# Hybrid decoder step on eight cores: conversions in halves, a fourth weight slot in the first pass, kept rows' x from the input, new rows' outputs later, own banks for sample sums

## The chip, the cores and the metric

The kernel runs on the 8 cores of one Trainium2 chip, the same program on each, with no traffic between them. The time is the device time of the slowest core in microseconds (us), as the median of several runs. Each core has TensorE (PE, matrix products into eight PSUM banks `pb0` to `pb7`), VectorE (DVE), ScalarE (ACT), GpSimd (POOL) and SyncE (SP), and sixteen DMA engines. Here GpSimd issues the DMAs that cast float32 to bf16 on the way, and SyncE all that do not cast.

## The reference

One layer of a decoder trunk over 16,384 prompt tokens with 16 learned meta tokens ahead of them, and over 128 sample sequences of 8 new tokens each, with caches. For each token:

```python
qa, ka, va, hq, hf, hi, hg, ga, gb = split_columns(x @ w_in_l)
o_attn = sliding-window (128) attention, 16 heads, 4 kv heads, meta tokens always visible, sinks
q, k, v, log_f = hgrn_gates(hq, hf, hi, lb)          # f = lb + (1 - lb) * sigmoid(hf)
o_hg = gated linear recurrence, 8 heads with 128 x 128 states (chunks of 64 in the prompt)
o_hg = rms_norm(o_hg) * silu(hg)
merged = sigmoid(ga) * o_attn + sigmoid(gb) * o_hg
x = layer_norm(ALPHA * x + merged @ w_out_l)
x = layer_norm(ALPHA * x + (gelu(conv3(u)) * val) @ w_down_l)      # u, val = split(x @ w_up_l)
```

Outputs are the new x of prompt and samples, the keys and values of meta tokens, last window and new sample tokens, and the final states. Weights are float32 in memory; the kernel multiplies in bf16.

## The kernel before, in words

Each core takes 2048 prompt tokens (four macro stages `st` = 1 to 4 of 512 tokens), 16 sample sequences (128 rows), and ahead of them a stage 0 of 640 columns: 512 tokens before the core's own, of which the last 128 (row block 3) are carried on as "kept rows", and the 128 sample rows (row block 4). Stage 0 computes gates, keys, values, attention and recurrence for its rows. The rest of their layer is done later: block 3 rides in stage 1 (`EXTRA`, `HOST`), block 4 in stage 3.

The weights are cut in 34 units of 128 x 4096 (1 MB in bf16): F0 to F3 (forget gate and recurrence query, two heads each), KV, Q0 and Q1, HI0 and HI1, HG, GB, GA (gates, two units each), O (2), UP (11), DN (6). Every stage passes through its units in a fixed order: stage 0 F0, F1, KV, F2, F3, Q0, Q1, HI0, HI1; stage 1 F0, F1, KV, F2, F3, Q0, Q1, HI0, HI1, GA0, GA1, HG0 and so on. Three buffers `wbuf` take them in turn (`SLOT`, NWB = 3). At the step of unit i the load of unit i + 2 is issued. It waits until TensorE is done with unit i - 1, whose buffer it takes, and until that unit's store to memory has landed.

A unit's first use is a casting load by GpSimd from the float32 `W` (L1547; the set `CAST`: nine units in stage 0, the others in stage 1). SyncE stores the cast unit to `Wb` (L1689), and later uses are SyncE's plain loads from there (L1651). Five of the UP units are instead converted from memory to memory by GpSimd, one DMA of the whole unit each (L1586, `CONVERT`), at the steps F2, F3, Q0, Q1 and HI0 of stage 1, each after TensorE is done with the unit before.

The order of all the work is one list, `ORDER`, written by hand by `step_order()`. Each engine's program walks that list and picks the kinds of step that it has something to do for, so a step's place in the list is its place in every engine's queue. Queues run strictly in order, and waits are on semaphores. PSUM banks come from rings: `fill(ring, ...)` takes the ring's next bank and waits until the last user's result was read. Projections use ring D (banks 0 to 2), scores ring C (3 and 4), most others ring M (5 to 7).

Steps that matter here:

- `hf`, `hq` (head h): products for forget gate and query; ScalarE takes the tanh (L994, L1003).
- `lna`, `lnb`: ScalarE's logarithm (L1011), VectorE's running sum (L1275), two exponentials (L1015, L1016), and VectorE's products up to `keT` (L1310), with casts on GpSimd (L1593 to L1596). `lna` of head h waits for `keT` of head h - 2. `ket` is TensorE's transpose of `keT`.
- `kd`, `kvm`, `kv`: keys, the meta tokens' keys and values, values. ScalarE copies the meta row into `kv32` (L1038), SyncE writes it out (`metakv`, wait at L1708), and row block 4 goes into the same `kv32` (L1053) and out (`kvs`).
- `keepx`: SyncE writes x of blocks 3 and 4 to memory (`kx`, L1713); `bringx` in stages 1 and 3: SyncE reads it back (L1733) for the block's GA product.
- `keep`: SyncE writes seven tensors of stage 0 to memory at the end of stage 1's F3, and `load_norms` follows at Q0 (L1668, L1670).
- `sats`, `sata`: sample scores with exponentials (L1141), sample sums.

Stage 0's buffers overlay those of the later stages, with unused room (`gap0`) between them.

## Time and profile before

| | |
|---|---|
| median of 3 runs | 1513.87 us (1511.97 to 1516.35) |
| the profiled execution | 1508.19 us, its span on the slowest core 1507.1 us |
| spans of the eight cores | 1487.2 to 1507.1 us |
| busy: PE, DVE, ACT, POOL | 84%, 65%, 49%, 12% of the span |
| DMA | 247.54 MB, mean 164 GB/s |
| casting weight loads (29, 1024 KB each) | 12.3 us to landing, median |
| weight loads from `Wb` (116) | 5.3 us |
| whole-unit conversions (5) | 17.6 us |
| reads of `kx` (2, 256 KB each) | 9.3 us |

The slowest core's trace is the one shown. Every time in it counts from the start of its span. A line such as `PE pb L647 <- DMA sb_wbuf<-Wb` says that TensorE's instruction of line 647 waited for the DMA that fills `wbuf` from `Wb`. In a timeline the brackets at the end of a line give how long the engine was idle before it and what ended that.

### The profile page before, as it was taken

Reading aid. Unit: us, or ns where it says so; the run is one execution under the profiler, and the core shown is the slowest. Engines: PE = TensorE matmul, PEld = TensorE weight load, DVE = VectorE, ACT = ScalarE, POOL = GpSimd, SP = SyncE. Lnnn points to the kernel's source line nnn. Section 1 sums busy time; section 2 is a strip of 40 time slices with the busy share of each in tenths; the row PEclk is TensorE's granted clock in tenths of the full one; section 3 lists DMA queues with packets and bytes.
Section 4 is the critical chain, followed back from the end, with each engine's and each line's share of the span. In section 5 each row is a group of like instructions: output and inputs, shape, how many; then the busy total and the mean of one; then the engine's idle time right before and its main releaser. Section 6 shows DMA issues by size and latency. Waiting matters only on the chain.

```text
span 1507.1 us, 27009 instructions; the slowest of 8 cores (1487.2 to 1507.1 us)
## 1 busy us (share of the span) xinstructions
PE 1271.2 (84%) x8436; PEld 632.0 (42%) x8436; DVE 973.4 (65%) x1954; ACT 732.9 (49%) x1322; POOL 187.5 (12%) x230
## 2 busy tenths in 40 slices
PE   3657693799799999897888999987999998977996
PEld 2433441344344444443444444443555444433442
DVE  1544553267656567788588576777686676786745
ACT  1554643474355445753555447734665346634530
POOL 1230112010000022030333220000000220000001
PEclk9888887799999999999999999999999998997998
DMA  9799299948468898355587544233334329242443
GB/s 172 142 223 207 87 145 211 196 100 237 144 171 200 217 224 240 127 197 168 197 269 207 189 161 144 108 126 129 140 113 149 137 102 231 100 141 98 167 141 112
DMA packets 67517, 247.54 MB, mean 164 GB/s; under 512 B 10242, under 2 KB 31874, under 8 KB 44882
## 3 DMA queue, kind: packets, MB, share of 16 engines
q1 hardware_dynamic: 54706, 201.92, 40.3%
q0 software_dynamic: 12672, 43.88, 19.4%
q8 instruction: 73, 1.20, 0.3%
q14 instruction: 66, 0.54, 0.1%
HBM read 237.34 MB, written 61.50 MB: 198 GB/s over the span
## 4 chain that ended last, share of the span: by engine, by line
PE 53%; DMA 15%; DVE 14%; issue 8%; ACT 5%; SPq 3%; POOL 1%; DVEq 1%; ACTq 0%; POOLq 0%
PE pb L640 28%; PE pb L647 13%; PE pb L966 6%; DMA sb_wbuf<-Wb 6%; DMA sb_wbuf<-W 3%; DMA ss_xmT<-xmT 2%; DMA Wb<-sb_wbuf 2%; DVE sb_stat L1242 2%; SPq L1689 1%; SPq L1670 1%; DMA sp_kb<-kx 1%; DVE sp_x L1435 1%; PE pb L657 1%; ACT sb_tg L1079 1%; DVE sp_x L1249 1%
## 5 line engine op out<-in xcount | busy, mean ns | idle before, releaser
L640 PE MATMUL pb<-sp_ke,sb_wbuf 128*128 128x512 bf16 x1408 | 321.0, 382 | 3.5 <-ACT sp_ke L1184 1.4
L640 PEld LDWEIGHTS pb<-sp_ke,sb_wbuf 128*128 128x128 bf16 x1408 | 134.5, 98 | 155.1 <-issue 10.1
L647 PE MATMUL pb<-sb_wbuf,sb_xTb 128*128 128x512 bf16 (+1 forms) x576 | 135.6, 387 | 27.0 <-DMA sb_wbuf<-Wb 27.0
L647 PE MATMUL pb<-sb_wbuf,sp_xTb 128*128 128x512 bf16 (+1 forms) x576 | 134.7, 382 | 9.4 <-DVE sp_bufA L1445 7.8
L1204 ACT ACTIVATE sp_rg<-pb 128x512 f32<-128x512 f32 x88 | 52.6, 598 | 137.1 <-PE pb L640 129.7
L1350 DVE TENSOR_TENSOR sb_xe<-sb_xe,sb_masks 128x512 bf16<-128x512 bf16 x136 | 55.3, 422 | 98.8 <-ACT sb_xe L1110 96.4
L647 PE MATMUL pb<-sb_wbuf,sp_kb 128*128 128x512 bf16 x352 | 91.8, 409 | 22.4 <-ACT sp_kb L1165 11.1
L1079 ACT ACTIVATE sb_tg<-pb 128x512 f32<-128x512 f32 x108 | 64.3, 596 | 90.6 <-PE pb L647 84.5
L640 PE MATMUL pb<-sb_xTb,sb_wbuf 128*128 128x512 bf16 x416 | 102.2, 402 | 6.8 <-DMA sb_wbuf<-Wb 5.1
L966 PE MATMUL pb<-sb_wbuf,sb_xe 128*128 128x512 bf16 x448 | 99.3, 379 | 4.9 <-DMA sb_wbuf<-W 3.3
L640 PE MATMUL pb<-sp_xTb,sb_wbuf 128*128 128x512 bf16 x416 | 94.0, 379 | 1.4 <-DVE sb_xe L1491 1.4
L647 PEld LDWEIGHTS pb<-sb_wbuf,sb_xTb 128*128 128x128 bf16 x576 | 56.2, 103 | 86.4 <-issue 34.7
L1484 DVE SCALAR_TENSOR_TENSOR sp_rg<-sp_rg,sb_cw 128x512 f32<-128x512 f32 (+1 forms) x110 | 73.9, 671 | 15.5 <-ACT sp_rg L1207 13.4
L1486 DVE SCALAR_TENSOR_TENSOR sp_rg<-sp_rg,sb_cw 128x512 f32<-128x512 f32 (+1 forms) x110 | 75.4, 685 | 11.5
L647 PEld LDWEIGHTS pb<-sb_wbuf,sp_xTb 128*128 128x128 bf16 x576 | 53.8, 100 | 65.5 <-issue 14.3
L1110 ACT ACTIVATE sb_xe<-pb 128x512 bf16<-128x512 f32 x136 | 73.5, 598 | 0.0
L1594 POOL CAST sp_bufA<-sp_gt 128x512 bf16<-128x512 f32 x32 | 27.8, 869 | 352.5 <-DVE sp_gt L1294 352.5
L640 PE MATMUL pb<-ss_xTw,sb_wbuf 128*128 128x256 bf16 (+1 forms) x272 | 40.1, 313 | 36.8 <-DMA sb_wbuf<-W 36.5
L966 PEld LDWEIGHTS pb<-sb_wbuf,sb_xe 128*128 128x128 bf16 x448 | 43.6, 98 | 58.6 <-issue 6.7
L1207 ACT ACTIVATE sp_rg<-pb,sb_cb,sb_cw 128x512 f32<-128x512 f32 x88 | 68.0, 772 | 0.0
L640 PEld LDWEIGHTS pb<-sb_xTb,sb_wbuf 128*128 128x128 bf16 x416 | 41.2, 102 | 57.4 <-issue 17.8
L1275 DVE TENSOR_TENSOR_SCAN sp_rg<-sb_rmask,sp_rg 128x512 f32<-128x512 bf16 x32 | 38.5, 1220 | 40.0 <-ACT sp_rg L1011 40.0
(271 smaller groups left out, 2171.3 us busy)
## 6 DMA issues: line engine op xcount, KB each, us to landing
sb_wbuf<-Wb SPq DMA_DIRECT2D x116, 1024.0 KB, 5.3
sb_wbuf<-W POOLq DMA_DIRECT2D x29, 1024.0 KB, 12.3
Wb<-sb_wbuf SPq DMA_DIRECT2D x29, 1024.0 KB, 10.7
sb_xe<-xtok SPq DMA_DIRECT2D x34, 256.0 KB, 5.2
y<-sp_x SPq DMA_DIRECT2D x16, 512.0 KB, 3.0
Wb<-W POOLq DMA_DIRECT2D x5, 1024.0 KB, 17.6
sp_bufA<-s SPq DMA_DIRECT2D x10, 512.0 KB, 4.9
hs<-sp_bufA SPq DMA_DIRECT2D x10, 512.0 KB, 4.6
```

Source lines behind the costliest of these rows:

```text
L640: ins = pe.matmul(pb[b][:, 0:n], lhsT=w[:, k, c4 * 128:(c4 + 1) * 128], rhs=rhs(k), start=(k == 0), stop=(k == 7))
L647: ins = pe.matmul(pb[b][0:m, a:512], lhsT=lhs(k), rhs=w[:, k, a:512], start=(k == 0), stop=(k == 7))
L966: ins = pe.matmul(pb[b][:, :], lhsT=t["hT"][m][:, jr:jr + 128], rhs=w[U_DN + 3 * chh + kg][:, kq, :], start=(m == 0), stop=(m == NFF - 1))
L1079: act.activation(out=tg[n % 2][:], in_=pb[bank(kind, st, half, j)][:, :], func=AF.Tanh, scale=0.5).then_inc(*G["tg"].up(st, kind, half, j))
L1110: act.activation(out=eT[n % 3][:, h2, :], in_=pb[bank("sc", st, j, k, h2)][:, :], func=AF.Exp).then_inc(*G["eT"].up(st, j, k, h2))
L1204: act.activation(out=t["uc"][m % 2][:, 2:514], in_=pb[b][:, :], func=AF.Copy).then_inc(*G["uc"].up(st, m))
L1207: act.activation(out=t["ct"][m % 2][:], in_=pb[b][:, :], func=AF.Identity, scale=cw[:, m, 2:3], bias=cb[:, m:m + 1]).then_inc(*G["ct"].up( ...
L1242: dve.bn_stats(out=stat6[n][:, hh, :], in_=src[:, hh * 512:(hh + 1) * 512]).then_inc(*G["ln_bn"].up(which, st, j, hh))
L1275: dve.tensor_tensor_scan(out=bb[:, :], data0=rmask[:, 0:640 if st == 0 else 512], data1=bb[:, :], initial=0.0, op0=ALU.mult, op1=ALU.add). ...
L1350: ins = dve.tensor_tensor(out=e, in0=e, in1=masks[:, mi:mi + 2, :].unsqueeze(2).broadcast_to([128, 2, 2, 128]), op=ALU.mult)
L1484: dve.scalar_tensor_tensor(out=co, in0=u1, scalar=cw[:, m, 1:2], in1=co, op0=ALU.mult, op1=ALU.add).then_inc(*G["conv1"].up(st, m))
L1486: dve.scalar_tensor_tensor(out=co, in0=u0, scalar=cw[:, m, 0:1], in1=co, op0=ALU.mult, op1=ALU.add).then_inc(*G["conv"].up(st, m))
```

## The change

1. Conversions: each of the five is two DMAs, one for each half of the columns, and they are issued at the steps F1, KV, F2, F3 and Q0 of stage 1.
2. A fourth weight buffer, `wbuf3`, in the unused room of stage 0. Stage 0's nine units take four buffers in turn, later ones three as before, in another rotation. `PREV` and `NEXT` give the unit whose buffer a load takes and the step at which it is issued: in stage 0 at step i the load of unit i + 3, from stage 1 on i + 2 as before. The fourth unit (F2) is loaded at the start. VectorE waits in stage 1 for the store of HI0, since `keT` overlays `wbuf3`.
3. The x of kept rows is no longer written to memory and read back. `bringx` is now GpSimd's, a casting DMA from the input.
4. The meta row has a buffer of its own (`km32`), and SyncE writes out `metakv` and `kvs` at the step HI1 of stage 0. In stage 0 the `lna`/`lnb` steps of heads 0 to 3 start ahead of the first key copy and are woven with `kvm` and `kv`.
5. Sample scores use banks 3 to 5, sample sums 6 and 7.
6. At the start `xmT` is loaded ahead of the second weight; the masks are loaded at the step Q0 of stage 0.

```diff
             put(st, *ku)
-            weave(st, [[k] for k in kd], ln_steps(0))
-            put(st, *vu, *kv)
+            weave(st, ln_steps(0), [[kd[0]], [kd[1]], [*vu], [kv[0]], kv[1:]])
...
         dense += f_unit(1, 0) + f_unit(1, 1) + [[(1, ("unit", U_KV)), (1, ("kd", 0))], [(1, ("kd", 1))]]
         items = [(3, k) for k in range(4)]
-        back = [[("ket", h)] for h in range(4, 8)] + [[("keepx",)]]
+        back = [[("ket", h)] for h in range(4, 8)] + [[]]
...
-SLOT = {su: i % NWB for i, su in enumerate(UNITS)}
+FIRST = sum(st == 0 for st, _ in UNITS)
+SLOTS = [i % (NWB + 1) if i < FIRST else (FIRST + 1 + i) % NWB for i in range(len(UNITS))]
+PREV = [max([p for p in range(i) if SLOTS[p] == n], default=None) for i, n in enumerate(SLOTS)]
+SLOT = dict(zip(UNITS, SLOTS))
+NEXT = {p + 1: i for i, p in enumerate(PREV) if p is not None}
...
 CONVERTED = list(range(U_UP, U_UP + 10, 2))
-CONVERT = dict(zip([(1, ("unit", u)) for u in (U_F + 2, U_F + 3, U_Q, U_Q + 1, U_HI)], CONVERTED))
+CONVERT = dict(zip([(1, ("unit", u)) for u in (U_F + 1, U_KV, U_F + 2, U_F + 3, U_Q)], CONVERTED))
...
-        RING_D, RING_C, RING_M, RING_K, RING_N, RING_ALL = (0, 1, 2), (3, 4), (5, 6, 7), (3,), (4, 5, 6, 7), tuple(range(8))
+        RING_D, RING_C, RING_M, RING_K, RING_N, RING_S, RING_T, RING_ALL = (0, 1, 2), (3, 4), (5, 6, 7), (3,), (4, 5, 6, 7), (3, 4, 5), (6, 7), tuple(range(8))
...
+        km32 = lnpa[0:16, 3328:3840]
...
-            ss("gap0", [128, 6656], BF16)
+            wbuf.append(ss("wbuf3", [128, 8, 512], BF16))
+            ss("gap0", [128, 2560], BF16)
...
-                    b = fill(RING_C, ("ss", k, "new", h2), G["eS"], k, "new", h2)
+                    b = fill(RING_S, ("ss", k, "new", h2), G["eS"], k, "new", h2)
...
-                bo = fill(RING_M, ("sav", k), G["oaT"], k)
-                bd = fill(RING_M, ("sden", k), G["recs"], k)
...
                     act.wait_ge(*G["mm_meta_kv"].at("kv"))
-                    act.activation(out=kv32[0:16, :], in_=pb[bank("kvm")][0:16, :], func=AF.Copy).then_inc(*G["kv32"].up("m"))
+                    act.activation(out=km32, in_=pb[bank("kvm")][0:16, :], func=AF.Copy).then_inc(*G["kv32"].up("m"))
...
                     act.wait_ge(*G["mm_kv"].at(st, j))
                     if (st, j) in ((0, 4), (NST - 1, 3)):
-                        if st == 0:
-                            act.wait_ge(*G["o_metakv"].at())
-                        else:
+                        if st:
                             act.wait_ge(*G["o_new"].at())
                         act.activation(out=kv32[:], in_=pb[b][:, :], func=AF.Copy).then_inc(*G["kv32"].up(st, j))
...
-                    elif st == 0:
-                        act.wait_ge(*G["keepx"].at(4))
...
                         dve.wait_ge(*G["S32"].at(st - 1, 3, 7))
+                    if h == 0 and st == 1:
+                        dve.wait_ge(*G["wst3"].at(U_HI))
...
+                if PREV[i] is not None:
+                    before = UNITS[PREV[i]]
                     sig, key = W_DONE.get(before, (G["v"], ()))
                     pool.wait_ge(*sig.at(*key))
                     if before in CAST:
...
-                    if i + NWB - 1 < len(UNITS) and UNITS[i + NWB - 1] in CAST and i > 0:
-                        load(i + NWB - 1)
+                    if i in NEXT and UNITS[NEXT[i]] in CAST:
+                        load(NEXT[i])
+                    if st == 0 and s[1] == U_Q:
+                        pool.dma_start(out=masks[:], in_=masks_d.rearrange("i p q -> p i q")).then_inc(*G["c_masks"].dma())
                     if st == 0 and s[1] == U_Q + 1:
                         load_x(1)
...
                         u = CONVERT[st, s]
                         sig, key = W_DONE.get(UNITS[INDEX[st, s[1]] - 1], (G["v"], ()))
                         pool.wait_ge(*sig.at(*key))
-                        pool.dma_start(out=Wb_d[u], in_=W_d[u]).then_inc(*G["wc"].dma(u))
+                        for half in range(2):
+                            cs = slice(2048 * half, 2048 * half + 2048)
+                            pool.dma_start(out=Wb_d[u][:, cs], in_=W_d[u][:, cs]).then_inc(*G["wc"].dma(u, half))
+                elif kind == "bringx":
+                    j = s[1]
+                    pool.wait_ge(*G["tr_ke"].at(HOST[j], 7))
+                    src = xT_d[:, :, 384:512] if j == 3 else xsT_d[:, :, :]
+                    pool.dma_start(out=E["xT"], in_=src).then_inc(*G["bringx"].dma(j))
...
             pool.dma_start(out=xTw[:, :, 0:512], in_=xT_d[:, :, 0:512]).then_inc(*G["xTw"].dma("halo"))
             pool.dma_start(out=xTw[:, :, 512:640], in_=xsT_d[:, :, :]).then_inc(*G["xTw"].dma("sample"))
             load(0)
+            pool.dma_start(out=xmT[:], in_=xmT_d[:, :, :]).then_inc(*G["c_xmT"].dma())
             load(1)
...
             load(2)
-            pool.dma_start(out=xmT[:], in_=xmT_d[:, :, :]).then_inc(*G["c_xmT"].dma())
-            pool.dma_start(out=masks[:], in_=masks_d.rearrange("i p q -> p i q")).then_inc(*G["c_masks"].dma())
+            load(3)
...
                         sp.dma_start(out=Wb_d[u], in_=wbuf[n][:].rearrange("p k c -> p (k c)")).then_inc(*G[f"wst{n}"].dma(u))
-                    if i + NWB - 1 < len(UNITS) and UNITS[i + NWB - 1] not in CAST and (st, u) != (NST - 1, U_O + 1) and (st < 2 or u != U_KV):
-                        load(i + NWB - 1)
+                    if i in NEXT and UNITS[NEXT[i]] not in CAST and (st, u) != (NST - 1, U_O + 1) and (st < 2 or u != U_KV):
+                        load(NEXT[i])
+                    if st == 0 and u == U_HI + 1:
+                        sp.wait_ge(*G["kv32"].at("m"))
+                        sp.dma_start(out=metakv_d[:, :], in_=km32).then_inc(*G["o_metakv"].dma())
+                        sp.wait_ge(*G["kv32"].at(0, 4))
+                        sp.dma_start(out=kvs_d[:, :], in_=kv32[:]).then_inc(*G["o_new"].dma())
                     if st == 1 and u == U_Q:
+                        sp.wait_ge(*G["o_metakv"].at())
                         sp.wait_ge(*G["oaT"].at(1))
                         sp.wait_ge(*G["tr_s"].at())
...
-                elif kind == "kvm":
-                    sp.wait_ge(*G["kv32"].at("m"))
-                    sp.dma_start(out=metakv_d[:, :], in_=kv32[0:16, :]).then_inc(*G["o_metakv"].dma())
-                elif kind == "keepx":
-                    sp.wait_ge(*G["xTw"].at("sample"))
-                    for i in range(2):
-                        sp.dma_start(out=kx_d[i], in_=xTw[:, :, 384 + 128 * i:512 + 128 * i]).then_inc(*G["keepx"].dma(3 + i))
...
-                elif kind == "bringx":
-                    j = s[1]
-                    sp.wait_ge(*G["tr_ke"].at(HOST[j], 7))
-                    sp.wait_ge(*G["keepx"].at(4))
-                    sp.dma_start(out=E["xT"], in_=kx_d[j - 3]).then_inc(*G["bringx"].dma(j))
...
-                elif kind == "kv" and (st, s[1]) == (0, 4):
-                    sp.wait_ge(*G["kv32"].at(0, 4))
-                    sp.dma_start(out=kvs_d[:, :], in_=kv32[:]).then_inc(*G["o_new"].dma())
```

## Rows read from the trace of the kernel before

**Rows 1.** The list of cores: span, mean granted TensorE clock.

```profile
core 3: 1507.1 us, clock 0.944
```

**Rows 2.** The page: tenths busy in 40 slices of 37.7 us.

```profile
PE   3657693799799999897888999987999998977996
...
DMA  9799299948468898355587544233334329242443
```

**Rows 3.** Waits of TensorE, 0 to 350: total, times, longest (us).

```profile
PE pb L640 <- DMA sb_wbuf<-W: 36.5, 3, 24.5
...
PE pb L647 <- ACT sb_kv L1038: 11.8, 1, 11.8
PE pb L761 <- ACT sb_xe L1141: 10.9, 2, 8.1
```

**Rows 4.** Timeline of TensorE, 0 to 200: start, us, instruction, idle before and its releaser.

```profile
40.17 1.46 PE L640 MATMUL pb<-ss_xTw,sb_wbuf 128*128 128x384 bf16 x8 [0.68 <-DMA sb_wbuf<-W]
...
60.65 3.55 PE L647 MATMUL pb<-sb_wbuf,ss_xTw 128*128 128x512 bf16 x8 [11.85 <-ACT sb_kv L1038]
...
93.41 5.97 PE L640 MATMUL pb<-ss_xTw,sb_wbuf 128*128 128x256 bf16 x32 [11.33 <-DMA sb_wbuf<-W]
...
148.26 3.57 PE L640 MATMUL pb<-sb_xTb,sb_wbuf 128*128 128x512 bf16 x8 [5.13 <-DMA sb_wbuf<-Wb]
```

**Rows 5.** Timeline of TensorE, 199 to 300.

```profile
243.60 5.95 PE L647 MATMUL pb<-sb_wbuf,sb_xTb 128*128 128x512 bf16 x16 [16.97 <-DMA sb_wbuf<-Wb]
...
250.28 1.89 PE L647 MATMUL pb<-sb_wbuf,sb_xTb 128*128 128x512 bf16 x8
...
252.73 0.28 PE L684 MATMUL pb<-sb_v_st,sb_xe 128*128 128x65 bf16 x4 [0.24 <-DVE sb_xe L1350]
...
266.63 3.57 PE L647 MATMUL pb<-sb_wbuf,sb_xTb 128*128 128x512 bf16 x8 [9.98 <-DMA sb_wbuf<-Wb]
...
286.97 3.57 PE L647 MATMUL pb<-sb_wbuf,sp_kb 128*128 128x512 bf16 x8 [6.36 <-DMA sp_kb<-kx]
```

**Rows 6.** Timeline of ScalarE, 0 to 70.

```profile
59.94 0.57 ACT L1038 ACTIVATE sb_kv<-pb 16x512 f32<-16x512 f32 x1
...
65.58 1.28 ACT L994 ACT_TABLE_LOAD   x1 [0.36 <-PE pb L640]
```

**Rows 7.** Waits of SyncE, 0 to 340: total, times, longest.

```profile
SPq L1708 <- ACT sb_kv L1038: 20.2, 1, 20.2
```

**Rows 8.** Timeline of GpSimd, 0 to 350.

```profile
79.41 0.53 POOL L1547 DMA_DIRECT2D sb_wbuf<-W  x1 [14.06 <-DMA Wb<-sb_wbuf]
...
186.73 0.59 POOL L1586 DMA_DIRECT2D Wb<-W  x1
...
239.48 0.56 POOL L1547 DMA_DIRECT2D sb_wbuf<-W  x1
```

**Rows 9.** Timeline of VectorE, 66 to 250.

```profile
101.98 0.68 DVE L1310 TENSOR_TENSOR ss_kb<-ss_gt,sb_dec 128x512 bf16<-128x512 f32 x1
...
107.38 0.68 DVE L1310 TENSOR_TENSOR ss_kb<-ss_gt,sb_dec 128x512 bf16<-128x512 f32 x1
...
238.37 0.69 DVE L1310 TENSOR_TENSOR sp_kb<-sp_gt,sb_dec 128x512 bf16<-128x512 f32 x1
```

**Rows 10.** DMA issues of the whole span, the same columns.

```profile
ss_xmT<-xmT POOLq DMA_DIRECT2D x1, 64.0 KB, 35.9
```

**Rows 11.** DMA of 205 to 220: packets, MB, share of 16 engines; landing.

```profile
q0 software_dynamic: 64, 1.57, 103.9%
q1 hardware_dynamic: 166, 0.30, 5.7%
...
sb_wbuf<-Wb SPq DMA_DIRECT2D x1, 1024.0 KB, 35.1
```

**Rows 12.** Timeline of SyncE's DMA issues, 0 to 350.

```profile
208.28 0.80 SPq L1651 DMA_DIRECT2D sb_wbuf<-Wb  x1
```

**Rows 13.** Section 6 of the page: count, KB each, median us to landing.

```profile
Wb<-sb_wbuf SPq DMA_DIRECT2D x29, 1024.0 KB, 10.7
```

More of the change, by code:

```diff
@@ L614, in pe_program @@
             pe = nc.tensor
-            turn = {RING_D: 0, RING_C: 0, RING_M: 0, RING_K: 0, RING_N: 0, RING_ALL: 0}
+            turn = {RING_D: 0, RING_C: 0, RING_M: 0, RING_K: 0, RING_N: 0, RING_S: 0, RING_T: 0, RING_ALL: 0}
             release = [None] * 8
@@ L758, in sample_scores @@
                     hs = slice(h2 * 64, (h2 + 1) * 64)
-                    b = fill(RING_C, ("ss", k, "win", h2), G["eS"], k, "win", h2)
+                    b = fill(RING_S, ("ss", k, "win", h2), G["eS"], k, "win", h2)
                     for a in range(16):
@@ L765, in sample_scores @@
                     hs = slice(h2 * 64, (h2 + 1) * 64)
-                    b = fill(RING_C, ("ss", k, "met", h2), G["eS"], k, "met", h2)
+                    b = fill(RING_S, ("ss", k, "met", h2), G["eS"], k, "met", h2)
                     for a in range(16):
@@ L1639, in load @@
                 n = SLOT[st, u]
-                before = UNITS[i - NWB]
+                before = UNITS[PREV[i]]
                 sig, key = W_DONE.get(before, (G["v"], ()))
@@ L1647, in load @@
                 elif st == 1:
-                    sp.wait_ge(*G["wc"].at(CONVERTED[-1]))
+                    sp.wait_ge(*G["wc"].at(CONVERTED[-1], 1))
                 elif st == 2 and (1, u) in CAST:
```

9 lines of the change are left out of this document (4 added, 5 removed).

## The prediction

> **What bounds the kernel now.** I read the list of cores first, then where TensorE waits, then the timelines of the stretches in which those waits lie. The eight cores run one program without talking to each other; core 3 is the slowest with 1507.1 us, at a mean clock of 0.944 [rows 1]. From slice 8 on (301 us) TensorE is at eight or nine tenths nearly throughout, so there it is the bound and this change touches nothing of it. Before that it stands at three to seven in seven of eight slices, while the DMA engines stand at seven to nine tenths in seven of the eight slices, with one gap, two tenths in 151 to 188 [rows 2]. In these 301 us TensorE waits 36.5 us for weights of the casting loads (24.5 of it the start), 11.8 for ScalarE's copy of the meta keys (L1038) and 10.9 for the sample's exponentials [rows 3]. The timelines place the rest. Stage 0: row 4 of K/V starts at 60.65 after 11.85 us, unit Q1 at 93.41 after 11.33; stage 1: unit F1 goes on at 148.26 after 5.13 us [rows 4], HI0 starts at 243.60 after 16.97, HI1 at 266.63 after 9.98, GA0 at 286.97 after 6.36, for `kx` [rows 5]. Eight 512-column products take 3.57 us right behind such a wait and 1.89 soon after: a granted clock of half. So a stall costs 1.7 us more than its length.
>
> I take the parts in the order of time and say by how much TensorE is then earlier ("lead"). "Old" times are of the trace before.
>
> **The K/V unit (new gate order, `km32`).** ScalarE evacuates the meta row only at 59.94, behind the gates of heads 0 to 3, and loads its tanh table for F2's first result at 65.58, to 66.9 [rows 6]. I walked the new order with the old durations. ScalarE: first log to 42.0, key copy, second log, head 0's exponentials, second key copy at 45.9; VectorE ends head 0 at 48.4; third log and head 1's exponentials to 50.5; then the meta row. TensorE does row 4 from 51 to 54.7 instead of 60.65 to 64.2. ScalarE ends head 2's exponentials at 55.8, head 3's at 57.6, rows 2 to 4 around them, and the table at 60.5. So two waits take the place of one, K/V row 2 for the second key copy and F2 for rows 2 to 4, and of 11.85 us about half goes: lead 6.3 at F2. Bounds: 0 if VectorE's chain holds F2 where it was, 12 if nothing takes the place; the walk is the nearest.
>
> **Fourth slot, late outputs, first DMAs.** SyncE waits 20.2 us for that meta row [rows 7]. Behind it stands F2's store, which Q1's slot needs, so GpSimd issues Q1's load only at 79.41 [rows 8]. The change takes the wait out of SyncE's queue and gives Q1 the slot of K/V. What holds the load then is GpSimd's own order: it stands behind head 3's casts, about 60.3. Two casting loads and two stores took 15.7 us after the start (24.5 to 40.17 [rows 4]), 7.8 us a load; with 8 to 15 it is there at 68 to 75, and TensorE wants it at 75.8. So the 11.33 go. Next is VectorE: its last product of head 5 comes at 101.98 because lna/lnb of heads 5 to 7 stand behind Q1's results, that of head 6 at 107.38 [rows 9], 5.4 later. Head 4's is not delayed by Q1 (81.8 with the lead), so heads 5 and 6 follow at 87.4 and 92.8, head 7 at 96 where it was 110.5: lead 15 at HI1, out of 6.3 + 11.3 + 1.7 (HI0's small wait) + 2 (slow clock) = 21 without that chain. If Q1's load came at 85, 9 of these would be lost. `xmT` ahead of the second weight: up to 0.5. The masks go out at 70, behind three weights; 64 KB of `xmT` behind two or three weights took 35.9 us at the start [rows 10], where the first weight was itself still waiting. At 7.8 each they land at 93, first used at 101: 8 us of cover.
>
> **Stage 1, F0 and F1.** F1's load stood in SyncE's queue behind HI1's store and the two writes of `kx`. They are gone, and it is issued one unit sooner. The 5.13 go, with 1.7 of slow clock: lead 22.
>
> **Own banks for sample sums.** The 8.1 us [rows 3] are for ScalarE, which then stands behind head 3's gates of stage 1. A third bank lets one more group of products start; the next waits for the same exponential. 0 to 2.8 (the first wait); I take 0.5.
>
> **Conversions and kept x.** Old issues: the first at 186.73 [rows 8], then four more at units up to HI0, the last next to GA0's load at 239.48. By their waits the new ones go out at old 143, 162, 187, 197 and 207: two of five move into the gap of two tenths. What one does to its neighbours: in 205 to 220 GpSimd's queue held the engines at 103.9% with 64 packets, 25 KB each; SyncE's, with over 3 MB issued, got 0.30 MB through, and HI0's weight landed 35.1 us after issue [rows 11], from 208.28 [rows 12]. In halves, a row of a conversion is 4 KB. A 1 MB store, mostly next to casting loads with rows of 8 KB, landed in 10.7 us [rows 13]; that is my row for sharing in small pieces. Kept tensors (2 MB, from 197) and HI0 are 32 us by it, so HI0 at 229, at worst 233. TensorE wants it at 226.6. But the weight is not what is late next: the first `av` (252.73 [rows 5]) needs a masked exponential that VectorE reaches after its last product of head 7, at 238.37 [rows 9] + 0.7. So it comes at 240.2, lead 12.5 more, and a weight 7 us late costs nothing. HI1's weight is due at 244, when GpSimd's queue has had no conversion for 30 us: its 9.98 + 1.7 go as well.
>
> `bringx` is now a cast on GpSimd's queue, behind GA0's weight (239.48 [rows 8]), stage 2's x and GA1's weight, 3.25 MB with its own. At 7.8 us a MB it lands at 265, where TensorE wants it at 256. Bounds: 252, at 3.9 us (the same 15.7 us with the stores counted, 4 MB), which is in time; 272 at 10. So the wait of 6.36 is replaced by one of about 10, and GA0 starts at old 266 instead of 287.0: 21 for this part (15 to 31). Behind `bringx` in GpSimd's order stand only HG0's load and `rsd`, 10 us from need. In stage 3 GpSimd's queue is empty: 0.
>
> The page *DMA: Bandwidth & Descriptors* of the Trainium skill (Queues, rings and completion order) has a DMA engine take turns between its queues, with typically 9 to 17 descriptors in a turn. By it a half's eight rows for each engine would be one turn of 32 KB and the halves would help nothing. The row of 205 to 220 agrees that a turn of GpSimd's is long; no row shows one made of small pieces. By the rule the time is that of case 3, 1487, by my row 1470.
>
> **Sum.** 15 + 7 + 0.5 + 21 = 43.5 us; behind GA0 nothing changes, so it lasts to the end. Against the profiled execution (1508.19 us, span 1507.1) that is 1464.7. The median of the runs, 1513.87, is 5.7 above that execution: 1470.
>
> **Cases.** A difference under 0.3% (4.5 us) can't be told from none.
> 1. As walked: 1470, own range 1458 to 1482. 50%.
> 2. `bringx` is in time too: 53.5, so 1460, down to 1450 if the chain of stage 0 also starts sooner. For it the gap that the early conversions fill; against it what stands ahead on GpSimd's queue. 15%.
> 3. The DMA engines stay the bound of stage 1: a turn of small pieces is as long as one large one, HI0 lands at 240, HI1 at 258, x at 276, and of 21 us 3 to 6 remain: 26 to 28 in all, 1487. The same comes out if the fourth load at the start holds up K/V's and stage 0 gives 6 less. For it seven slices of eight at seven to nine tenths; against it the two conversions that leave. 28%.
> 4. Slower: the early conversions starve the loads of K/V, F2, F3 and Q0 of stage 1. These are issued two units ahead, 14 to 23 us; if each lands like HI0's, 35 us after issue, each stalls 12 to 20, 60 in all: 1530. It decides from a landing time of some 25 us. These loads meet the emptiest slice, so 4%.
> 5. No change: VectorE's chains hold every point where it was, 1512. 3%.
>
> Faster 93%, within 0.3% 3%, slower 4%. The range, 1450 to 1497, leaves out cases 4 and 5, the low end of 2 and the worst of 3.
>
> **What would show it.** Right: F2 of stage 0 near 58; no wait for Q1's weight, head 7 done near 96; stage 1's F1 without a wait, its first `av` near 218 after a wait for VectorE's masks of about 5; HI0 and HI1 each under 3; `bringx` about 10, GA0 near 244. Wrong: a wait of over 8 us for a bf16 weight before 260, or a lead of 40 at GA0 that is smaller at the end.

## The result and the profile after

The changed kernel takes 1497.73 us (median of 4 runs, 1495.13 to 1498.4) where the kernel before, on the same chip, takes 1513.55 (1511.97 to 1516.35): a ratio of 0.9888, 95% interval 0.9872 to 0.9904. Timed again on another chip it was 0.988 (0.9833 to 0.9927). So the change gains 16 us, where 43.5 were predicted, and 1497.73 lies just outside the range of 1450 to 1497.

The profile shown is the execution of 1498.4 us. That of the kernel before is the one of 1508.19, quicker than any of the four executions that were timed, so the two profiled executions are only 10 us apart. First the list of cores of the changed kernel (span, mean granted clock of TensorE):

```profile
core 3: 1477.4 us, clock 0.956
...
core 5: 1496.9 us, clock 0.949
```

and one line of the same list of the kernel before, beside core 3's 1507.1 of [rows 1]:

```profile
core 5: 1495.3 us, clock 0.945
```

The core on which the whole prediction rests, core 3, has gained 29.7 us between these two executions and is now the fastest of the eight. Core 5 has lost 1.6 and is the slowest. In the other three executions of the changed kernel the slowest was core 1, 1 and 2. The eight spans lie 20 us apart before and after; their mean went from 1497.4 to 1488.5.

The page of the changed kernel, tenths busy in 40 slices of 37.4 us, against [rows 2]: the DMA engines' gap in the fifth slice is filled, and TensorE's first eight slices are barely fuller.

```profile
PE   3766786798899999987888999988999997977996
...
DMA  9998799666578896364787553234333339242443
```

TensorE's waits of core 5 in 0 to 350 us (total, times, longest), against [rows 3]:

```profile
PE pb L644 <- DMA sb_wbuf<-W: 31.0, 3, 24.0
PE pb L688 <- DVE sb_xe L1352: 14.3, 3, 13.5
PE pb L651 <- DMA sb_wbuf<-Wb: 12.1, 2, 8.0
PE pb L765 <- ACT sb_xe L1141: 11.1, 2, 8.7
PE pb L651 <- DMA sp_kb<-xT: 8.6, 1, 8.6
PE pb L651 <- DMA ss_wbuf<-W: 4.4, 1, 4.4
PE pb L644 <- ACT sb_v_st L1061: 3.5, 1, 3.5
```

Line 2 is new, and it is the largest after the start: TensorE waits 13.5 us for VectorE's product with the masks. The meta row's 11.8 us have become 3.5. The sample sums' wait is as it was.

Core 3's timeline of the changed kernel (start, us, instruction, idle before and its releaser), to be laid beside [rows 4, 5], which are of the same core:

```profile
54.40 8.89 PE L644 MATMUL pb<-ss_xTw,ss_wbuf 128*128 128x384 bf16 x48 [3.83 <-ACT sb_v_st L1061]
...
77.78 6.53 PE L644 MATMUL pb<-ss_xTw,sb_wbuf 128*128 128x256 bf16 x32 [3.13 <-DMA sb_wbuf<-W]
...
87.52 3.36 PE L651 MATMUL pb<-ss_wbuf,ss_xTw 128*128 128x512 bf16 x8 [3.20 <-DMA ss_wbuf<-W]
...
117.79 0.38 PE L688 MATMUL pb<-sb_v_st,sb_xe 128*128 128x65 bf16 x4 [14.15 <-DVE sb_xe L1352]
...
224.20 5.02 PE L651 MATMUL pb<-sb_wbuf,sb_xTb 128*128 128x512 bf16 x16 [4.95 <-DMA sb_wbuf<-Wb]
...
262.52 3.57 PE L651 MATMUL pb<-sb_wbuf,sp_kb 128*128 128x512 bf16 x8 [14.17 <-DMA sp_kb<-xT]
```

Q1 starts at 77.78 instead of 93.41, HI0 of stage 1 at 224.20 instead of 243.60, HI1 without a wait, GA0 at 262.52 instead of 286.97. I read the "lead" over the kernel before at the same instruction on every core. The last column is from a second trace of the changed kernel, taken on another chip (`again`):

| TensorE at | predicted | core 3 | median of the cores | core 5 | median in `again` |
|---|---|---|---|---|---|
| F2 of stage 0 | 6.3 | 9.6 | 6.9 | 6.2 | 7.0 |
| late in HI1 of stage 0 (old 115) | 15 | 14.5 | 11.5 | 10.2 | 11.7 |
| the first product with the masks | 15 | 0.6 | -1.6 | -3.0 | 0.7 |
| F2 of stage 1 | 22 | 8.0 | 4.2 | -2.4 | 6.0 |
| GA0 | 43.5 | 24.5 | 14.4 | 2.1 | 14.6 |
| the end | 43.5 | 28.7 | 10.7 | -2.0 | 8.4 |

So two things are to be explained: 11 to 14 us at the masks, on every core; and why core 3 gets most of the rest of the 43.5 and core 5 nothing of it.

**The masks.** GpSimd's and VectorE's timelines of core 5, changed kernel:

```profile
78.78 0.53 POOL L1549 DMA_DIRECT2D sb_wbuf<-W  x1 [9.54 <-DMA Wb<-sb_wbuf]
79.31 1.03 POOL L1574 DMA_DIRECT2D sb_masks<-masks  x1
```

```profile
96.90 0.69 DVE L1312 TENSOR_TENSOR ss_kb<-ss_gt,sb_dec 128x512 bf16<-128x512 f32 x1
...
119.54 1.43 DVE L1352 TENSOR_TENSOR sb_xe<-sb_xe,sb_masks 128x512 bf16<-128x512 bf16 x4
```

and its DMA issues (count, KB each, median us to landing), of 78.5 to 79.3 us, which is HI1's load alone, and of the whole span:

```profile
sb_wbuf<-W POOLq DMA_DIRECT2D x1, 1024.0 KB, 21.2
```

```profile
sb_masks<-masks POOLq DMA_DIRECT2D x1, 288.0 KB, 39.7
```

Head 7's last product is at 96.90, as forecast (96). The masks go out at 79.31, not 70, for they stand behind HI1's load, which waits for a store until 78.78; and they take 39.7 us, not 23. By the Trainium skill's page *DMA: Bandwidth & Descriptors* (SWDGE vs HWDGE vs iDMA) only one queue is allocated to GpSimd's DMAs; this trace agrees in that the 288 KB, issued right behind HI1's 1 MB, land behind it: HI1's weight is there at 100.0, the masks at 119.0.

What stands ahead is not the whole of it, for 19 us still lie between the two landings. The masks are 9 x 128 rows of 128 elements, 1152 small pieces where a weight has 128 rows of 4096, and they are slow wherever they stand. On the eight cores they take 34 to 38 us at the start in the kernel before, 40 to 43 in `masks_start`, and 30 to 38 in `masks_first`, where they go out ahead of HI1's load. The shortest are 20 to 32 us, in the kernels with three buffers, in which GpSimd issues nothing for the next 15 to 20 us. How much of it is the pieces and how much the queue, no run separates.

**The cores.** Where core 3 of the kernel before waits 16.97 and 9.98 us for HI0's and HI1's weights [rows 5], its core 5 has, in the same execution:

```profile
221.52 5.30 PE L647 MATMUL pb<-sb_wbuf,sb_xTb 128*128 128x512 bf16 x16 [3.20 <-DMA sb_wbuf<-Wb]
...
251.96 3.57 PE L647 MATMUL pb<-sb_wbuf,sb_xTb 128*128 128x512 bf16 x8 [14.30 <-DMA sb_wbuf<-Wb]
```

HI0's wait is 14.0 to 17.0 us on four cores and 3.0 to 3.7 on the other four, though all run one program. The four with the short wait then wait longer for HI1, so the two belong together (us, cores 0 to 7; the sums are of unrounded values):

| | 0 | 1 | 2 | 3 | 4 | 5 | 6 | 7 |
|---|---|---|---|---|---|---|---|---|
| before: HI0 | 3.7 | 16.1 | 3.3 | 17.0 | 14.0 | 3.2 | 16.2 | 3.0 |
| before: HI1 | 16.0 | 10.0 | 14.8 | 10.0 | 11.8 | 14.3 | 12.0 | 12.7 |
| before: both | 19.7 | 26.1 | 18.1 | 27.0 | 25.9 | 17.5 | 28.2 | 15.7 |
| changed: both | 19.7 | 14.9 | 8.5 | 5.0 | 6.7 | 12.1 | 11.2 | 8.6 |

The change saves 22 us of the two on core 3, nothing on core 0, and 10 on the median, and the time is that of whichever core is slowest.

Nor does a core keep its place. Core 3's span in the four executions of the changed kernel is 1477.4, 1481.4, 1494.7 and 1493.3 us, and that of the kernel before, on the other chips, 1488 to 1514. In `again` its lead at the end is 17.9 and core 5's is 9.5. So core 3's 29.7 us set a slow core of one execution beside the quickest of another. The medians of the eight cores, and the times over several executions, are what can be compared.

### The profile page after: what moved, and what is told of

The parts are those of the page before. It is cut to its first block, busy times and chain, and to the rows that moved or that the text cites. A ratio compares the mean times of both kernels' runs of the same rounds, so it can differ in the third digit from the quotient of the medians.

```text
span 1496.9 us, 27007 instructions; the slowest of 8 cores (1477.4 to 1496.9 us)
## 1 busy us (share of the span) xinstructions
PE 1272.8 (85%) x8436; PEld 632.6 (42%) x8436; DVE 974.0 (65%) x1954; ACT 732.8 (49%) x1322; POOL 192.6 (13%) x237
## 4 chain that ended last, share of the span: by engine, by line
PE 54%; DMA 15%; DVE 15%; issue 8%; ACT 5%; SPq 1%; POOL 1%; DVEq 1%; ACTq 0%; POOLq 0%
PE pb L644 28%; PE pb L651 13%; PE pb L970 7%; DMA sb_wbuf<-Wb 5%; DMA sb_wbuf<-W 4%; DMA sb_masks<-masks 3%; DMA Wb<-sb_wbuf 2%; DVE sb_stat L1242 2%; DVE sb_S L1390 1%; DMA sp_kb<-xT 1%; DVE sp_x L1437 1%; PE pb L661 1%; ACT sb_tg L1081 1%; DVE sp_rg L1435 1%; DVE sp_x L1249 1%
## 5 line engine op out<-in xcount | busy, mean ns | idle before, releaser
L651 PE MATMUL pb<-sb_wbuf,sb_xTb 128*128 128x512 bf16 (+1 forms) x576 | 132.6, 381 | 12.1 <-DMA sb_wbuf<-Wb 12.1
L1488 DVE SCALAR_TENSOR_TENSOR sp_rg<-sp_rg,sb_cw 128x512 f32<-128x512 f32 (+1 forms) x110 | 75.4, 685 | 11.8 <-DVE sp_rg L1486 0.5
L1621 POOL TENSOR_SCALAR sp_bufA<-sp_bufA,sb_rowmask 128x1024 bf16<-128x1024 bf16 x16 | 48.8, 3048 | 116.1 <-PE pb L822 111.0
L651 PEld LDWEIGHTS pb<-sb_wbuf,sp_kb 128*128 128x128 bf16 x352 | 34.5, 103 | 67.8 <-issue 37.4
## 6 DMA issues: line engine op xcount, KB each, us to landing
sb_wbuf<-W POOLq DMA_DIRECT2D x27, 1024.0 KB, 12.7
Wb<-W POOLq DMA_DIRECT2D x10, 512.0 KB, 16.1
```

Of the source, the lines that this page charges most:

```text
L651: ins = pe.matmul(pb[b][0:m, a:512], lhsT=lhs(k), rhs=w[:, k, a:512], start=(k == 0), stop=(k == 7))
L1488: dve.scalar_tensor_tensor(out=co, in0=u0, scalar=cw[:, m, 0:1], in1=co, op0=ALU.mult, op1=ALU.add).then_inc(*G["conv"].up(st, m))
L1621: pool.tensor_scalar(out=kem, in0=ke4, scalar1=rowmask[:, q:q + 1], scalar2=None, op0=ALU.mult).then_inc(*G["kem"].up(q))
```

## The experiments

All ratios are to the kernel before on the same chip, with the 95% interval; where TensorE's waits are given without a fence they are the median of the eight cores.

**1. The masks.** Their issue is moved back to the start (`masks_start`), or only ahead of HI1's load (`masks_first`).

```diff
+            pool.dma_start(out=masks[:], ...)          # masks_start: ahead of load(3)
             load(3)
...
-                    if st == 0 and s[1] == U_Q:
-                        pool.dma_start(out=masks[:], ...)   # masks_first: the same lines ahead of load(NEXT[i])
```

> The changed kernel with the masks loaded where they stood before the change, behind the third weight at the start. Theory A (the masks' place cost the 13 us): TensorE's wait for VectorE's masked exponential at the first attention product of stage 0 (13.5 us, seven cores 12 to 14) is gone; three microseconds of transfer move to the start and the waits for Q1 and HI0 grow by up to 3; x of stage 1 becomes the next wait, 3 to 6 us. Time about 1490, between 1486 and 1494. Rival B (the transfers as a whole bound stage 0, the masks only carry the wait): the same 13 us stand at the first products of stage 1, for its x; time 1496 to 1499.

> The changed kernel with the masks issued ahead of HI1's weight instead of behind it, at the same step. Theory A: they land about 86 to 92 instead of 119, needed at 107, so the 13.5 us wait is gone; HI1's weight lands 3 us later, still in time; the wait for stage 1's x as in the run with the masks at the start. Time 1487 to 1493, at or below that run's. Rival B: 1496 to 1499.

`masks_start` 0.9864 (0.9836 to 0.9892), `masks_first` 0.9893 (0.9863 to 0.9923). In both the 13 us for the masks are gone, and the better of the two is 3.6 us ahead of the changed kernel, which the intervals can't tell from none. With `masks_first` HI1's weight is what comes late, by 9.0 us on the median. Its slowest core's waits:

```profile
PE pb L651 <- DMA sb_wbuf<-W: 9.6, 1, 9.6
```

**2. The conversions.** `conv_whole`: the changed kernel with one DMA each at the new steps. `conv_late`: with halves, but at the old steps. `conv_only`: the kernel before with nothing but the new steps.

```diff
-                        for half in range(2):
-                            cs = slice(2048 * half, 2048 * half + 2048)
-                            pool.dma_start(out=Wb_d[u][:, cs], in_=W_d[u][:, cs]).then_inc(*G["wc"].dma(u, half))      # conv_whole
+                        pool.dma_start(out=Wb_d[u], in_=W_d[u]).then_inc(*G["wc"].dma(u))
...
-... for u in (U_F + 1, U_KV, U_F + 2, U_F + 3, U_Q)]       # conv_late; conv_only the other way round
+... for u in (U_F + 2, U_F + 3, U_Q, U_Q + 1, U_HI)]
```

> The changed kernel with each of the five conversions again as one DMA, at the new steps. If small pieces give SyncE's queue its share, as I had assumed, this loses it: HI0's wait in stage 1 grows from 6 (median of the cores) to 12 or more, and the time by 5 to 12 us, to 1503 to 1510. Rival (a turn of small pieces is as long as one large one, or the bytes alone count): HI0's and HI1's waits stay within 3 us, the time within 1495 to 1501.

> The changed kernel with the conversions, in halves, at the old steps F2, F3, Q0, Q1 and HI0. If it is the two conversions that left the crowded stretch which lowered the waits for HI0 and HI1, they come back: 27 us together as before on the slower cores, time up by 5 to 12, 1503 to 1510. If it was the halves that did it, the waits stay at about 10 together and the time within 1495 to 1501.

> The kernel before, with the five whole conversions at the new steps (F1, KV, F2, F3, Q0 of stage 1) and nothing else of the change. Theory: this edit alone carries the gain in stage 1, since undoing it in the changed kernel cost 22 us at GA0. HI0's and HI1's waits (8.8 and 10.9, medians of the cores, 26 to 28 together on the slower ones) fall to 8 to 12 together, lead at GA0 10 to 17, time 1498 to 1506. Rival: the step only pays with the rest of the change (an earlier stage 0, no kx on SyncE's queue); the lead stays under 5 and the time within 1509 to 1516.

`conv_whole` 0.9877 (0.9854 to 0.9899), `conv_late` 1.0048 (1.003 to 1.0066), `conv_only` 0.9873 (0.9847 to 0.9899). The steps are worth 1.6% (24 us) in the changed kernel and 19 us alone, the halves nothing that can be told. A pair of halves lands no sooner than a whole. The DMA issues of the whole span, the changed kernel and then `conv_whole`:

```profile
Wb<-W POOLq DMA_DIRECT2D x10, 512.0 KB, 16.1
```

```profile
Wb<-W POOLq DMA_DIRECT2D x5, 1024.0 KB, 16.5
```

The two halves of a weight go out 0.5 us apart, so 16.1 is a median over firsts and seconds and no price of 512 KB alone.

With `conv_late` the change as a whole is a loss. Its slowest core, TensorE's timeline:

```profile
265.74 3.57 PE L651 MATMUL pb<-sb_wbuf,sb_xTb 128*128 128x512 bf16 x8 [23.42 <-DMA sb_wbuf<-Wb]
...
291.49 3.49 PE L651 MATMUL pb<-sb_wbuf,sp_kb 128*128 128x512 bf16 x8 [12.01 <-DMA sp_kb<-xT]
```

**3. The order of K/V and the late outputs alone.** `kv_only`: the kernel before with the new gate order, `km32` and the outputs at HI1's step.

```diff
-            weave(st, [[k] for k in kd], ln_steps(0))
-            put(st, *vu, *kv)
+            weave(st, ln_steps(0), [[kd[0]], [kd[1]], [*vu], [kv[0]], kv[1:]])
```

> The kernel before, with the new gate order in the K/V unit, the meta row's own buffer and the late outputs, and nothing else. Theory: 7 us of lead at F2 as in the changed kernel; SyncE's queue is free, so Q1's load is issued some 8 us sooner and its wait shrinks; the masks are early in this kernel. Lead at HI1 8 to 14, still 6 to 12 at GA0; time 1502 to 1508. Rival (the DMA engines bound stage 0 in the kernel before as well): the 7 us come back as waits for Q1, HI0 and x of stage 1, lead at GA0 under 3, time 1511 to 1516.

0.9949 (0.9934 to 0.9965), 7.7 us. In the profiled execution the median lead is 7.1 at F2, 9.5 at Q1, 7.0 at F1 of stage 1, 3.4 at GA0 and none at the end.

**4. The fourth slot.** `three_slots`: the changed kernel with `i % NWB` throughout.

```diff
-SLOTS = [i % (NWB + 1) if i < FIRST else (FIRST + 1 + i) % NWB for i in range(len(UNITS))]
+SLOTS = [i % NWB for i in range(len(UNITS))]
...
-            load(3)
```

> The changed kernel with three weight buffers in stage 0 as before. If the DMA engines bound stage 0 (they stood at 1.0 from 5 to 135 us), the fourth buffer only changes the order: Q1's wait grows by 2 to 6 and the masks' shrinks by as much, nothing is left at stage 1's first products, time 1495 to 1500. Rival (as I had predicted): without it Q1's load waits for F2 and 5 to 10 us are lost for good, 1502 to 1508.

> The changed kernel with three slots, timed once more in more rounds. Theory A (the fourth load only puts 1 MB more ahead of the masks while the DMA engines are full, and costs what it delays, 5 to 8 us): 0.981 to 0.986. Theory B (the fourth slot is worth nothing either way, the masks' wait going into another): 0.987 to 0.990.

0.9835 (0.981 to 0.986), then, timed again, 0.988 (0.9857 to 0.9904). The first looked like a gain; the two hardly overlap, and taken together the fourth slot is worth nothing that can be told. Without it the masks are in time, for they no longer stand behind HI1's load, but that load goes out 19 us after them and is waited for, so the lead late in HI1 is 4 to 7 us and not 11.5. Q1 waits 3 to 4 us with three slots or four, and 4 in `kv_only`, so it was the late outputs that brought its load forward.

**5. The kept rows' x.** `kx_back`, and again as `kx_again`: x is written to `kx` and read back by SyncE, as before.

```diff
-                    pool.dma_start(out=E["xT"], in_=src).then_inc(*G["bringx"].dma(j))
+                    sp.dma_start(out=E["xT"], in_=kx_d[j - 3]).then_inc(*G["bringx"].dma(j))
```

> The changed kernel with the kept rows' x written to memory and read back by SyncE as before. The cast on GpSimd's queue was waited for 8.9 us (median of the cores), the read of kx 6.2: so GA0's wait falls to 4 to 7, and 0.5 to 1 us of transfers return to stage 0. Time 1493 to 1498, no difference that can be told. Rival: SyncE's queue, which then stands behind ket 7 before it can store and load weights, costs more than that: 1500 to 1505.

> The changed kernel with the kept rows' x kept and brought back by SyncE, timed once more in more rounds. Theory A (bringx on GpSimd's queue costs 7 to 9 us by its wait): ratio 0.980 to 0.985, its interval below 0.987, the changed kernel's own ratio less one per mille. Theory B (the first result was a lucky one): 0.987 to 0.990, as the changed kernel.

0.9826 (0.9786 to 0.9866) and 0.9825 (0.9797 to 0.9853), 9 us better than the changed kernel. The median wait for x is 2.1 and 2.9 us where the changed kernel has 8.9. The slowest core's timeline in `kx_again` where [rows 5] waited 6.36 and the changed kernel 8.6:

```profile
263.04 1.89 PE L652 MATMUL pb<-sb_wbuf,sp_kb 128*128 128x512 bf16 x8 [0.62 <-DMA sp_kb<-kx]
```

The changed kernel issues it at 253.18 on core 5 and has it 16.2 us later; SyncE's read of `kx` at that place lands in 8.7 (`kx_again`).

**6. The banks.** `banks_old`: ring C for the sample scores and ring M for the sums, as before.

> The changed kernel with the sample sums in the old banks (two for the scores, three shared with the rest for the sums). Theory A (own banks bring what was predicted, 0.5 us, or nothing): ratio 0.989 within 0.002, the wait of the second head's scores at 181 us still 8 to 9 us. Theory B (a hidden gain, since the waits at 161 and 181 us are there in either): 2 us or more slower, 0.991.

0.9886 (0.9869 to 0.9903): nothing.

**7. What holds stage 0?** `small_stores` stores an eighth of each bf16 weight in stage 0; later stages read that eighth eight times over, so only the first 150 us are read.

```diff
-                        sp.dma_start(out=Wb_d[u], in_=wbuf[n][:].rearrange("p k c -> p (k c)")).then_inc(*G[f"wst{n}"].dma(u))
+                        cs = slice(0, 512 if st == 0 else 4096)
+                        sp.dma_start(out=Wb_d[u][:, cs], in_=wbuf[n][:].rearrange("p k c -> p (k c)")[:, cs]).then_inc(*G[f"wst{n}"].dma(u))
```

> The changed kernel with each store of a bf16 weight in stage 0 cut to an eighth (128 x 512 of 128 x 4096); stages 1 and later read that eighth eight times over where they read the weight, so their products are other ones, and their times aren't read. Only the first 150 us are. Theory A (the 16 DMA engines are full in stage 0, and the stores are a third of their bytes): the loads beside them land sooner, the waits for the weights of K/V and Q1 and HI0 (3.5, 4.0 and 4.4 us) go or halve, the masks land within 25 us of their issue, and the product with the masks waits less than 5 us; the first product of stage 1 starts 15 to 20 us earlier than in the changed kernel. Theory B (GpSimd's queue itself, one load after the other at 8 to 10 us whatever else moves, is what makes them late): waits as before within 2 us, the masks' wait 11 us or more.

The waits for the weights of Q1 (4.1 us in the changed kernel) and HI0 (4.6) are gone on every core, and the one for the masks is 2.2 us at most (13.2). Two numbers missed: the masks still take 31.4 us, but they go out at 70.68 instead of 79.31; and the lead at the first product of stage 1 grew by 8 us on the median, not 15 to 20, since stage 1's x is next. Core 0:

```profile
103.66 0.28 PE L688 MATMUL pb<-sb_v_st,sb_xe 128*128 128x65 bf16 x4 [0.68 <-DVE sb_xe L1352]
...
125.86 3.57 PE L644 MATMUL pb<-sb_xTb,sb_wbuf 128*128 128x512 bf16 x8 [12.71 <-DMA sb_xTb<-xT]
```

So the bytes hold these waits. The windows (us; busy time and count of PE, PEld, DVE, ACT, POOL; clock; DMA share, GB/s) of 0 to 135 us, the changed kernel:

```profile
0.00:135.00 135.00, 79.67 (x572) 48.93 (x573) 51.68 (x129) 55.27 (x106) 27.59 (x52) 0.89 1.01 194
```

and its DMA queues in the same window (packets, MB, share of 16 engines), then those of the kernel before:

```profile
q0 software_dynamic: 6317, 14.18, 74.9%
q1 hardware_dynamic: 2631, 11.93, 25.7%
```

```profile
q0 software_dynamic: 6247, 13.96, 70.3%
q1 hardware_dynamic: 3462, 10.08, 24.5%
```

0.749 of 135 us for 14.18 MB is 7.1 us of all engines per MB cast, and 0.257 for 11.93 is 2.9 per MB that is not: by these means a weight with its store costs an estimated 10 us of the DMA engines, most of it the cast, and the window is full. The means hold for this mix of packets only. In `small_stores`, where the large stores are cut, the same window has

```profile
q0 software_dynamic: 6373, 14.35, 71.2%
q1 hardware_dynamic: 4653, 3.88, 17.6%
```

which is 6.7 us per MB cast and 6.1 per MB that is not, in packets of 0.8 KB on the mean instead of 4.5. The share of the engines fell from 1.01 to 0.89 with 8 of 26 MB gone.

**8. What holds 230 to 265 us?** `small_conv`: `conv_whole` with an eighth of each conversion.

```diff
-                        pool.dma_start(out=Wb_d[u], in_=W_d[u]).then_inc(*G["wc"].dma(u))
+                        pool.dma_start(out=Wb_d[u][:, 0:512], in_=W_d[u][:, 0:512]).then_inc(*G["wc"].dma(u))
```

> The changed kernel with whole conversions that copy only an eighth (128 x 512) of each of the five weights; their loads read that eighth eight times over, so the products of the second part are other ones. It takes 5 x 2.6 MB of traffic off the DMA engines between 145 and 235 us and leaves every queue's order. Theory A (bytes on the DMA engines hold the waits of 230 to 265 us): the waits for HI0's weight (6 us) and for x (9 to 12) go to under 2, and the lead over the kernel before at 287 us grows from 12 to 14 us to 25 or more. Theory B (the order of GpSimd's and SyncE's queues holds them): both stay within 3 us of what they are.

Only the time up to GA0 is read: the products of the converted units are other ones, reading one eighth eight times over takes its own time, and the whole is 1.0208 of the kernel before. Each theory is right on one wait. HI0's is gone on every core, and ScalarE and VectorE take its place with 3.9 and 3.4 us; x is still waited for, 10.9 us on the median, so that is the queue: it is issued when the transposes are done, behind GA0's weight, stage 2's x and GA1's. The lead at GA0 is 17 and not 25. The slowest core:

```profile
229.09 0.39 PE L661 MATMUL pb<-sp_bufA,sb_kT_st 64*128 64x256 bf16 x4 [3.86 <-ACT sb_xe L1112]
232.93 0.38 PE L688 MATMUL pb<-sb_v_st,sb_xe 128*128 128x65 bf16 x4 [3.45 <-DVE sb_xe L1352]
...
262.88 1.01 PE L651 MATMUL pb<-sb_wbuf,sp_kb 128*128 128x512 bf16 x2 [12.65 <-DMA sp_kb<-xT]
```

**9. Do the gains add?** `again` is the changed kernel once more. `kx_three`: three slots, `kx` back and whole conversions. `kv_conv`: the kernel before with 3 and the new conversion steps. `kx_masks`: the changed kernel with `kx` back and the masks at the start. `best2`: that with whole conversions, the norms' parameters read at HI1's step and stage 2's x at GA1's.

> The changed kernel once more, as the yardstick for the other kernels of this chip. Expected by every theory: a ratio of 0.989 against the kernel before, with the masks' product in stage 0 waiting 12 to 14 us on every core.

> The changed kernel with three slots throughout, the kept rows' x written and read back by SyncE as before, and whole conversions. Theory A (the fourth slot's load and the kept rows' x on GpSimd's queue each cost what they cost alone, 8 and 9 us): ratio 0.989 - 0.005 - 0.006 = 0.978. Theory B (each only eases the same wait, that for the masks of 13 us, which either alone already took away or halved): one gain and not two, ratio 0.982 to 0.984, no better than the better of the two alone.

> The kernel before with two parts of the change alone: the earlier steps of the five conversions (whole), and the new order of K/V and decay steps with the outputs of the new rows later. The masks are issued at the start. Theory A (the gains of the two parts add: 19.2 us for the first alone, 7.7 for the second alone, together 27 of 1509): ratio 0.982. Theory B (the lead of 6 to 7 us that the second brings is eaten by the wait for HI1's weight in stage 1 unless the conversions are early, and so is worth more together with them): ratio 0.978 or less. Theory C (the lead only moves into a wait of the gates' part after 287 us): ratio 0.987, that of the conversions alone.

> The changed kernel with its four slots, but the masks issued at the start and the kept rows' x kept and brought back by SyncE, as before. Theory A (the waits for the masks, 13 us, and for x, 9, are two losses with an own price each): ratio 0.989 - 0.0024 - 0.0062 = 0.980, no wait for masks, none over 3 us for x. Theory B (what is issued on GpSimd's queue only moves the wait, since the 16 DMA engines are full until 135 us): the masks' wait comes back as one for HI0's weight or stage 1's x, and the ratio stays at that of kx_back, 0.9826, within 0.002.

> As kx_masks, with whole conversions, and two transfers out of the full stretch: the norms' parameters (SyncE, 512 KB each) are read at HI1's step of stage 1 and not at Q0's, and stage 2's x (GpSimd, 1 MB) at GA1's step and not at HI0's. Theory A (DMA time bounds 150 to 270 us of the span): 5 to 10 us less than kx_masks, ratio 0.974 to 0.977. Theory B (TensorE and VectorE bound it once HI1's wait is gone): ratio as kx_masks within 0.002.

`again` 0.988 (0.9833 to 0.9927), `kx_three` 0.9834 (0.9782 to 0.9886), `kv_conv` 0.9872 (0.9825 to 0.9919), `kx_masks` 0.9846 (0.9824 to 0.9867), `best2` 0.9868 (0.9846 to 0.9889). They do not add: `kv_conv` is as good as its second half alone (0.9873), and `kx_masks` no better than `kx_back`. Where the lead goes is plain in `kx_masks`: the masks are in time and the median lead at F1 of stage 1 is 14.2 (0.8 in the changed kernel); then K/V's weight is late, by 12.3 us on the median, and behind it the lead is 0.8. Its slowest core at K/V, then that of `kv_conv` at F1:

```profile
155.08 5.51 PE L645 MATMUL pb<-sb_xTb,sb_wbuf 128*128 128x512 bf16 x16 [15.59 <-DMA sb_wbuf<-Wb]
```

```profile
150.20 3.57 PE L640 MATMUL pb<-sb_xTb,sb_wbuf 128*128 128x512 bf16 x8 [16.09 <-DMA sb_wbuf<-Wb]
```

The full DMA engines alone do not make this wait. `masks_start` differs from `kx_masks` in nothing but x: it has the masks in time and no write of `kx`, and there neither F1's nor K/V's weight is waited for on any core. Its median lead is 8.4 at F1, 10.5 at F2 of stage 1 and 9.8 where TensorE is ready for HI0. SyncE's issues on core 3 of `kx_masks`, then on core 4 of `masks_start`:

```profile
107.17 14.46 SPq L1697 DMA_DIRECT2D Wb<-sb_wbuf  x1
...
140.38 1.28 SPq L1659 DMA_DIRECT2D sb_wbuf<-Wb  x3
```

```profile
105.07 0.32 SPq L1699 DMA_DIRECT2D Wb<-sb_wbuf  x1
...
119.50 18.02 SPq L1661 DMA_DIRECT2D sb_wbuf<-Wb  x2
```

The first line of each is HI1's store, the second begins with the load of K/V, which takes HI1's buffer and so waits until the store has landed. The DMA issues of 107 to 121 us in `kx_masks` and of 105 to 105.4 in `masks_start`:

```profile
Wb<-sb_wbuf SPq DMA_DIRECT2D x1, 1024.0 KB, 33.1
```

```profile
Wb<-sb_wbuf SPq DMA_DIRECT2D x1, 1024.0 KB, 14.3
```

With the two writes of `kx` ahead of it in SyncE's queue this store lands in 26 to 37 us, on every core of the nine kernels that have them; without them in 9 to 16, on every core of the other kernels with whole stores. (In `kv_conv` it is F1's load that stands right behind the store in the queue.) So taking these writes out was worth something behind stage 0, and the read by SyncE is worth more at GA0; a kernel with `kx` written at another place was not run. `best2` was forecast at 0.974 to 0.977 and is no better than the others: K/V's wait is 18.4 us there. None of the combinations is faster than `kx_back`, the best version found, and it beats both kernels.

## Why the prediction was wrong, step by step

- **K/V unit: right.** Predicted lead 6.3 at F2, measured 6.9 (core 3: 9.6), with the two small waits as named (1.7 and 3.5 us on core 5).
- **Q1's load: nearly right.** 3 us of wait are left of 11.3 on core 3 (4.1 of 10.0 on the median), head 7 is done at 96.9 for 96, and HI1 has 14.5 us of lead on core 3 for 15. But the late outputs did it, not the fourth slot (4).
- **The masks' cover: this term failed.** "At 7.8 each they land at 93, first used at 101: 8 us of cover" was wrong in issue (79, not 70) and in transit (39.7 us). The 8 us of cover became a wait of 13.2. 7.8 us came from a stretch of 15.7 us with two loads and two stores; the window of 135 us gives 7.1 + 2.9 = 10. I had a row for a small transfer behind casting loads that took 35.9 us [rows 10], and explained it away, and the list it is from has the masks themselves, at the start:

```profile
sb_masks<-masks POOLq DMA_DIRECT2D x1, 288.0 KB, 36.8
```

- **Stage 1, F0 and F1: right in size.** 7.4 us on core 3 between the masks and F2, and F1's wait is gone. The reason given, that HI1's store and the two writes of `kx` stood ahead of the load, is borne out: with the masks in time there is no wait at F1 or K/V in `masks_start`, and with the writes back as well one of 12.3 us on the median at K/V in `kx_masks` (9).
- **What lies under both: TensorE's lead in stage 0 was priced by the chains of engines alone.** The page had four slices of DMA at nine, seven, nine and nine tenths ahead of the gap [rows 2]. In a full stretch an earlier issue does not make the sum of the transfers shorter, and a wait taken away came back in part at the next transfer. With the masks in time 22 us of lead at stage 1's F2 should have been there; the most that a version had was 11.9 (`three_slots`), and `masks_start` has 10.5.
- **Conversions: right in size for core 3, and not for halves.** From F2 of stage 1 to GA0 core 3 gains 16.5 us for 21, with HI1's wait gone, HI0's 4.95 and x's 14.17, for "about 10". Alone the new steps bring 19 us at the end. The argument by small pieces was wrong: `conv_whole` is as fast, and HI0's weight is waited for no longer (4.5 us on the median, 7.4 with halves). The rule of the Trainium skill that the prediction weighed (*DMA: Bandwidth & Descriptors*, Queues, rings and completion order: turns of whole packets) agrees, in that halves changed nothing; if only the bytes counted, it would be the same.
- **`bringx`: a wait of the right size, but wrongly counted as a gain.** Once the conversions were early, SyncE's read of `kx` would have been late by only 2 to 3 us (medians of `kx_back` and `kx_again`), where x on GpSimd's queue is late by 8.9; having x there costs 9 us.
- **One core of one execution was taken for all.** The terms for HI0 and HI1 were read on core 3, where the two waits are 27.0 us; the median of the cores is 22.8, the least 15.7. That the sum seems good on core 3 (43.5 less the masks' 14 is 29.5, and its end moved 28.7) is luck, since its span differs by 17 us among executions of the changed kernel alone. The median core moved 10.7, and the kernel's time, which is the slowest core's, 16. I did not look at the other cores' lines, though their spans were 20 us apart.
- **Own banks:** 0.5 predicted, nothing measured; as good as right.

Case 3 ("the DMA engines stay the bound") was nearest to what happened, with 28%, and put 1487 on it. It missed the masks too, and its HI0 and HI1 did not stay late on core 3.

## What to carry to other kernels

Add up the time of the DMA engines over the stretch in question, cast and plain bytes apart, before crediting a lead inside it: where they are full, part of a wait that is removed comes back at the next transfer, and moving bytes out of the stretch is what helped here, as the conversions' new steps did. Look also at what each buffer waits for: a store behind many small packets in one queue holds its buffer, and so the next load. A small transfer that is moved behind large ones in the same queue, or that consists of small pieces, must be priced by the landing times of its like, not by its own bytes. And read a wait on every core, and in more than one execution, before it is entered in the sum: one program's cores can differ by more than the gain.
